# Eight of the 31 taps of a causal depthwise convolution as a VectorE chain instead of TensorE diagonal matmuls

**Profile.** How to read it: one execution, slowest core, us unless ns; L and a number is a source line. 1 busy time by engine, 2 the same in 40 slices (tenths; PEclk the granted TensorE clock), 3 DMA queues, 4 the chain that set the end, 5 groups by cost and what they waited for, 6 DMA issues and landing times.

```text
span 1650.7 us, 19049 instructions; the slowest of 8 cores (1642.5 to 1650.7 us)
## 1 busy us (share of the span) xinstructions
PE 1392.4 (84%) x6646; PEld 628.2 (38%) x6776; DVE 625.7 (38%) x969; ACT 437.3 (26%) x765; POOL 355.4 (22%) x129
## 2 busy tenths in 40 slices
PE   2487999799998649999951979989999864999995
PEld 0343444344443214444421434434444321444442
DVE  1531000454236762271176210035423676227117
ACT  0331222133211364320004312234321136432000
POOL 3003352100004000066400034400000400006640
PEclk8588999699999879999985999999999987999998
DMA  9907344134435433454454140003434543345412
GB/s 199 167 4 98 53 61 67 26 52 77 65 64 89 114 52 52 77 77 77 64 130 141 30 74 1 0 1 52 77 62 67 90 108 58 52 77 77 77 26 102
DMA packets 94754, 117.08 MB, mean 71 GB/s; under 512 B 2178, under 2 KB 88322, under 8 KB 94530
## 3 DMA queue, kind: packets, MB, share of 16 engines
q0 software_dynamic: 87360, 88.09, 35.2%
q1 hardware_dynamic: 7300, 27.77, 4.9%
HBM read 195.54 MB, written 8.39 MB: 124 GB/s over the span
## 4 chain that ended last, share of the span: by engine, by line
PE 74%; DVE 12%; issue 5%; DMA 3%; ACT 3%; POOL 2%; DVEq 0%; ACTq 0%; SPq 0%; POOLq 0%
PE bank L133 74%; DVE st L462 4%; DMA wb<-w_ada 2%; DVE x L477 2%; DVE x L479 1%; DVE x L845 1%; ACT h2T L505 1%; DMA xt<-xs 1%; POOL wb L354 1%; POOL dg L637 1%; ACT hT L505 1%; DVE sd L471 1%; DVE x L906 1%; PE bank L496 0%; DVE hT L500 0%
## 5 line engine op out<-in xcount | busy, mean ns | idle before, releaser
L133 PE MATMUL bank<-hT,wb 128*128 128x512 bf16 (+1 forms) x2258 | 425.5, 340 | 17.3 <-DVE mean L683 6.3
L133 PEld LDWEIGHTS bank<-hT,wb 128*128 128x128 bf16 x2304 | 191.1, 99 | 236.9 <-issue 34.2
L133 PE MATMUL bank<-u,dg 128*128 128x512 bf16 x1066 | 247.3, 382 | 18.1 <-POOL dg L637 17.0
L133 PE MATMUL bank<-h2T,wb 128*128 128x512 bf16 x1002 | 223.0, 382 | 4.2 <-ACT h2T L505 2.7
L133 PE MATMUL bank<-wb,fT 128*128 128x512 bf16 x1004 | 225.5, 379 | 1.1
L899 DVE TENSOR_TENSOR fT<-rr 128x512 bf16<-128x512 bf16 x128 | 103.9, 817 | 157.1 <-ACT rr L897 157.1
L133 PEld LDWEIGHTS bank<-u,dg 128*128 128x128 bf16 x1088 | 105.7, 98 | 151.1 <-issue 25.5
L133 PEld LDWEIGHTS bank<-h2T,wb 128*128 128x128 bf16 x1024 | 100.8, 99 | 126.0 <-issue 7.6
L133 PEld LDWEIGHTS bank<-wb,fT 128*128 128x128 bf16 x1024 | 97.5, 98 | 120.5 <-issue 7.2
L108 POOL DMA_DIRECT2D wb<-w_in x28 | 25.0, 894 | 520.6 <-PE bank L133 520.6
L354 POOL TENSOR_TENSOR wb<-wb,g2b 128x4096 bf16<-128x4096 bf16 x16 | 128.1, 8010 | 0.3
(11 more groups left out here) (86 smaller groups left out, 1154.8 us busy)
## 6 DMA issues: line engine op xcount, KB each, us to landing
wb<-w_in POOLq DMA_DIRECT2D x28, 1024.0 KB, 10.3
xt<-xs SPq DMA_DIRECT2D x32, 512.0 KB, 6.7
wb<-w_up POOLq DMA_DIRECT2D x16, 1024.0 KB, 8.6
wb<-w_down POOLq DMA_DIRECT2D x16, 1024.0 KB, 8.4
wb<-w_ada POOLq DMA_DIRECT2D x12, 1024.0 KB, 13.8
y<-x SPq DMA_DIRECT2D x16, 512.0 KB, 2.8
wb<-w_a_out POOLq DMA_DIRECT2D x4, 1024.0 KB, 10.6
wb<-w_b_out POOLq DMA_DIRECT2D x4, 1024.0 KB, 13.1
```

Of the source, the lines that this page charges most:

```text
L133: inst = pe.h.matmul(out, lhsT, rhs, start=self.first, stop=last)
```

**Timings so far.**

| | value |
|---|---|
| median of 3 runs | 1650.16 us |
| the profiled execution's own time | 1651.8 us |
| its span, on the slowest core | 1650.7 us |
| TensorE matmul busy | 1392.4 us (84%) |
| VectorE busy | 625.7 us (38%) |
| ScalarE busy | 437.3 us (26%) |
| GpSimd busy | 355.4 us (22%) |
| mean granted TensorE clock of that core | 0.917 of full speed |
| VectorE busy in the stretch 985 to 1100 us (convolution of block 1) | 3.74 of 115 us |

**Reference program.**

```python
h = _layernorm(x) * (1.0 + scale1) + shift1
z = jnp.einsum("bsd,de->bse", h, w_in[l]) + b_in[l]
a_val, a_gate, b_gb, b_gc, b_x, g_a, g_b = jnp.split(z, split_idx, axis=-1)
u = a_val * jax.nn.sigmoid(a_gate)
u = _causal_depthwise_conv(u, conv_a_w[l]) + conv_a_b[l]      # 31 taps, each channel by itself
u = jax.nn.silu(_layernorm(u, ln_a_g[l], ln_a_b[l]))          # LayerNorm over the 1024 channels
y_a = jnp.einsum("bsc,cd->bsd", u, w_a_out[l]) + b_a_out[l]
...
v = b_gb * _causal_depthwise_conv(b_gc * b_x, conv_b_w[l])    # 3 taps
...
```

**Change tried.** The taps 0 to 7 leave TensorE. VectorE computes them in f32, in a chain of one tensor_scalar and seven scalar_tensor_tensor operations, into one of two accumulators; the chain of a (j, s) is issued one (j, s) ahead. One more VectorE operation adds bank, bias and accumulator and writes `cbuf`; ScalarE makes `cbf` and `csq` from `cbuf` and no longer from the bank. GpSimd still builds all 31 diagonals. In the helper, an operation that overwrites something now also waits for the readers on its own engine.

```diff
--- before.py
+++ after.py
@@ -78,7 +78,7 @@
             assert not w.dead, ("write of dead res", w.name)
             self.wait_ev(w.w)
             for ev in w.r.values():
-                self.wait_ev(ev, same_ok=True)
+                self.wait_ev(ev)
 
     def mark(self, inst, reads=(), writes=()):
         self.idx += 1
@@ -639,27 +639,48 @@
                                               ALU.mult),
                     reads=[r_ident, r_pvec], writes=[r_dg[j_ % 2]])
 
+        NDT = 8
+        acc = [sb(OFF_TMP + 8192 + i * 2048, [128, 512], F32, "cacc") for i in range(2)]
+        r_acc = [newres("cacc%d" % i, OFF_TMP + 8192 + i * 2048, 2048) for i in range(2)]
+
+        def dve_taps(n_):
+            j_, s_ = divmod(n_, NS)
+            a_ = n_ % 2
+            base_ = 2 + 512 * s_
+            rd_ = [r_u[j_][s_], r_u[j_][s_ + 1], r_pvec]
+            for k in range(NDT):
+                wk = pvec[:, PV_CAW + j_ * 31 + k:PV_CAW + j_ * 31 + k + 1]
+                uk = u[:, j_, base_ + k: base_ + k + 512]
+                if k == 0:
+                    dve.op(lambda e: e.tensor_scalar(acc[a_], uk, wk, None, ALU.mult), reads=rd_, writes=[r_acc[a_]])
+                else:
+                    dve.op(lambda e: e.scalar_tensor_tensor(acc[a_], uk, wk, acc[a_], ALU.mult, ALU.add),
+                           reads=rd_ + [r_acc[a_]], writes=[r_acc[a_]])
+
         build_dg(0)
+        dve_taps(0)
         for j in range(8):
             d = j % 2
             for s in range(NS):
+                n = j * NS + s
                 bi = brot.next()
                 grp = PEGroup(pe, bank_res[bi])
                 base = 2 + 512 * s
-                for k in range(31):
+                for k in range(NDT, 31):
                     grp.mm(bank_ap[bi], dg[d][:, k, :], u[:, j, base + k: base + k + 512],
                            [r_dg[d], r_u[j][s], r_u[j][s + 1]], last=(k == 30))
                 if s == 0 and j + 1 < 8:
                     build_dg(j + 1)
                 flush_stats()
+                if n + 1 < 8 * NS:
+                    dve_taps(n + 1)
                 cab = pvec[:, PV_CAB + j:PV_CAB + j + 1]
-                act.op(lambda e: e.activation(cbuf[:, j, s * 512:(s + 1) * 512], bank_ap[bi], AF.Identity, bias=cab, scale=1.0),
-                       reads=[bank_res[bi], r_pvec], writes=[r_cb[j][s]])
+                cb_js = cbuf[:, j, s * 512:(s + 1) * 512]
+                dve.op(lambda e: e.scalar_tensor_tensor(cb_js, bank_ap[bi], cab, acc[n % 2], ALU.add, ALU.add),
+                       reads=[bank_res[bi], r_pvec, r_acc[n % 2]], writes=[r_cb[j][s]])
                 t = tmp_rot.next()
-                act.op(lambda e: e.activation(cbf[t], bank_ap[bi], AF.Identity, bias=cab, scale=1.0),
-                       reads=[bank_res[bi], r_pvec], writes=[r_cbf[t]])
-                act.op(lambda e: e.activation(csq[t], bank_ap[bi], AF.Square, bias=cab, scale=1.0),
-                       reads=[bank_res[bi], r_pvec], writes=[r_csq[t]])
+                act.op(lambda e: e.activation(cbf[t], cb_js, AF.Identity), reads=[r_cb[j][s]], writes=[r_cbf[t]])
+                act.op(lambda e: e.activation(csq[t], cb_js, AF.Square), reads=[r_cb[j][s]], writes=[r_csq[t]])
                 pend.append((s, t, j))
             if b == 0:
                 ada_tile(4 + j)
```

**Forecast.** VectorE was taken to set the pace in the convolution stages, its chain and GpSimd's builds excluding each other: +50 us in block 0, +59 in block 1, less 14 for first builds, +95 us; predicted 1742 us, range 1700 to 1772.

**After the run.** Slower: a run takes 5.2% more time than it did.

| | before | after |
|---|---|---|
| median | 1650.21 us (8 runs) | 1735.57 us (8 runs, 1734.66 to 1738.34) |
| ratio | | 1.0518 (95% interval 1.0506 to 1.0529) |
| profiled span, slowest core | 1650.7 us | 1734.6 us |
| mean granted TensorE clock of that core | 0.917 | 0.887 |
| VectorE busy | 625.7 us | 939.9 us |

The stages are counted from the start of the first diagonal build to the end of the last statistics matmul. Their growth, 39.3 and 46.0 us, makes up the whole difference of 85: outside the two stages, cores 0 and 4 differ from before by less than 2 us.

The account below looks back on a forecast made before the run.

Parts of the forecast that it names:

- VectorE becomes the pacemaker: Convolution stage: VectorE's chain and combination take 7.45 us a group, above TensorE's old 7.14, and statistics wait for the combination.
- A build holds the chain: Convolution stage: GpSimd's 6.83 us build and VectorE's two-SBUF-input links exclude each other, 21.7 us per channel group j.
- The sum: Both convolution stages: block 0 +50 us, block 1 +59 us, less 14 us for first builds already exposed: +95 us.
- A first tap or a combination may slip under a build: Convolution stage: these VectorE operations may run during a GpSimd build, worth a few us.
- TensorE has slack even at a lower clock: Convolution stage: TensorE, needing about 5.4 us a group after the change, has time to spare even at a lower clock.
- The added same-engine waits are small: Helper: waits for readers on an operation's own engine look small; no size in us was given.

**Why the prediction was right.**

The prediction said 1742 us, 92 slower, and 1735.57 us was measured, 85 slower. **The cause of the outcome is that GpSimd's builds of the diagonals and the new VectorE chain exclude each other, while VectorE had already become the pacemaker.** With the running sum moved to PSUM, so that no link had two SBUF inputs, and with all 16 builds and all 32 chains in place, the kernel took 1639.6 us (ratio to before 0.9931) instead of 1735.57.

1. *VectorE becomes the pacemaker.* The forecast was that a group's chain and combination take 7.45 us, against 7.14 us for TensorE's 31 tap and two statistics matmuls before. Right: VectorE was busy for 156 of the 170 us of block 1's stage (time in which a build holds an operation counts as busy), ScalarE waited for the combination, and TensorE for ScalarE. The size was a little high: a group not held by a build took 7.24 us. The seven links took 5.88 us as forecast, the first tap 0.49 instead of 0.65, and a few gaps were shorter. Over 32 groups that is 32 x 0.21 = 6.7 us.

2. *A build holds the chain.* The forecast was read from one earlier place: a VectorE operation with two SBUF inputs, mostly 0.69 us, that took 7.36 while GpSimd ran. It carried over in full. Held links cost 249.2 - 224 x 0.751 = 81.0 us, held first taps 43.3 - 32 x 0.486 = 27.7 us, together 108.7 (busy time of all links and all first taps, less their number times the free duration), and 16 builds of 6.83 us are 109.3. In sum VectorE's time is build plus chain; behind the first two builds of a block, each lengthened the seven links beside it, by 6.9 to 7.35 us in block 0 and by 6.4 to 6.6 in block 1. With 12 of the 16 builds left out the time fell by 78 us (12 x 6.83 = 82), to a ratio of 1.0048; with builds of 5.12 instead of 6.83 us it fell by 29 us (16 x 1.71 = 27).

   The Trainium skill, in "SBUF — State Buffer", section "Who interferes with whom", says that a VectorE instruction with two SBUF inputs contends with a GpSimd instruction that reads SBUF, and that one with at most one SBUF input, outside the 2-port modes, does not. The traces agree: links with both inputs in SBUF were held for up to 8.1 us, and with the sum in PSUM the 192 links averaged 0.755 us. The first tap, held with one SBUF input, fits only if it ran in such a mode, which no run here shows.

3. *The sum.* The forecast was +50 us in block 0, +59 in block 1, less 14 for the first build of each block, which had stalled TensorE before as well: 95. Measured were 39.3 and 46.0, 85.3. Of the 10 us, 6.7 are the shorter groups. The addition of an ada tile on VectorE cost 7.63 - 7.24 = 0.39 us instead of about 0.7 (22.4 less 21.7), 8 times: 2.5 us. The rest is under 1 us. That it is so little is in part luck: the holds were longer than the 6.83 us of a build in block 0 and shorter in block 1, and over the twelve builds that don't stand at the start of a block they come to 6.75 on average.

4. *A first tap or a combination may slip under a build.* For the first tap this step failed, without weight for the time. The prediction noted that it has only one tensor input. In fact the first tap of each block was held for 14.4 to 14.5 us, through two builds. For the combination, which reads the bank in PSUM and the accumulator in SBUF, it could not show in the profiled core: it took at most 0.748 us in 32 instances, but none of them ran beside a build there. In the kernel with the running sum in PSUM combinations did run inside builds, at 0.75 us.

5. *TensorE has slack even at a lower clock.* Right. The granted clock in block 1's stage fell from 0.97 to 0.81. After a wait of 7.7 us 23 matmuls took 7.2 us instead of 5.1: the first four of those us (1073.5 to 1077.5) ran at a granted clock of 0.50, the level of 1.2 GHz, and 1078.0 to 1080.5 at 1.00 again, 2.4 GHz. VectorE was never kept waiting by them: a free group took it 7.24 us, one with a build over 13.

6. *The added same-engine waits are small.* Not contradicted, but not closely measured: with them alone the ratio was 1.0033 (0.9991 to 1.0075), five of its six times within 1651.93 to 1654.33 us, and the trace's span grew from 1650.7 to 1651.7 us.

The 1.7 us that each group takes from TensorE were worth nothing here, since the same work became 7.24 us on an engine that then set the pace. With GpSimd's builds left out for the six later j of each block, the kernel still took 1.0048 of the time before: in block 1 the chain's 14.5 us per j stood against TensorE's 14.3, and the builds at the start of a block still held it. With the sum in PSUM the start of a block was free as well, and the stage of block 1 went from 124.4 to 120.5 us.

**What to carry to other kernels.**

Before work moves to an idle VectorE, look what GpSimd does in that stretch and where the operands lie: beside the builds a VectorE operation with two SBUF inputs added its time to GpSimd's instead of running next to it, and one stretched instance in the old trace (7.36 us where 0.69 is usual) is enough to see it. Then compare the period, not the busy share: eight taps cost 1.7 us on TensorE and 7.2 on VectorE, so splitting so many taps only moves the limit. If the chain must run beside GpSimd, keep its running operand in PSUM: here that took the kernel from 1.0518 to 0.9931 of the time before.

**What the runs showed of the hardware.**

- A tensor_scalar with one bf16 SBUF input and an f32 SBUF output (0.49 us for 512 elements) was held through two GpSimd builds, 14.48 us in block 0. With an f32 PSUM output it took 0.74 us and wasn't held. The Trainium skill's "SBUF — State Buffer", section "Who interferes with whom", names tensor_scalar among the operations that can enter a 2-port mode and then contend; the shorter 0.49 us is in keeping with such a mode, but no run here shows the mode itself.
- The same section says that issue order decides who blocks. Where GpSimd had been idle, the records agree: the link under way as a build began took its 0.75 us, the build's record grew to as much as 7.24 us instead of 6.83, and it was the next link that was held. Likewise the tap of 1029.94 us took 0.48, though the build of 1030.27 began beside it. Against that, the first tap of block 1 is recorded from 1009.61 and the first build from 1010.14, yet the tap waited, for both builds, without getting in between them. But GpSimd was in a DMA-issuing instruction from 1009.25 to 1010.12, with the builds directly behind it, and the links of 206.04 and 249.87 that began in such an instruction, 0.6 us ahead of a build, were held too (7.98 and 8.02 us). A DMA issue without a build behind it, at 315.24 us, held no link. GpSimd's spans are rough, so from when it has the port stays open.
- scalar_tensor_tensor with 512 elements took the same time with the running sum in SBUF (751 ns) and in PSUM (755 ns).
